# Two-layer block: the order of norm chains on VectorE, and of the two halves of a linear attention's output on TensorE

## What was changed

In `gla_out(1)` the state products run ahead of the score products, and each chunk's state products wait for that chunk's state alone (in `gla_out(0)` too, where scores stay first). The flag that opens the accumulation moves to the first state products, and the signal that a bank is ready moves to the last score product of that bank.

On VectorE the root for o_g moves to the place right after the sums of squares; the two low halves of the gate product that stood ahead of the two key squares move behind `k_r`; o_g's multiply moves between the keys' root and `k_r`; and the last low half of the output product moves from before the gating loop to behind it.

```diff
             def gla_out(tp):
                 both = [take(("go", l, tp, par)) for par in range(2)]
-                for par in range(2):
-                    pe.wait_ge(sems["gla_intra"], at("gla_intra", l, tp, par))
...
-                pe.wait_ge(sems["gla_state"], at("gla_state", l, 4 * tp + 3))
...
+                states_first = tp == 1
+                def from_scores():
+                    for par in range(2):
+                        pe.wait_ge(sems["gla_intra"], at("gla_intra", l, tp, par))
...
+                                if states_first and (tt, m) == (1, 1):
+                                    ins.then_inc(sems["psum_ready"], ready(("go", l, tp, par)))
+                def from_states():
                     for tt in range(2):
                         for cc in range(2):
                             ch = 4 * tp + 2 * tt + cc
                             if ch == 0:
                                 continue
+                            pe.wait_ge(sems["gla_state"], at("gla_state", l, ch))
+                            for m in range(2):
+                                for par in range(2):
...
+                                                           start=(states_first and tt == 0 and m == 0),
+                                                           stop=(not states_first and cc == 1), skip_group_check=True)
...
+                if states_first:
+                    from_states()
+                    from_scores()
+                else:
+                    from_scores()
+                    from_states()
...
-            mg_units = [u for u, _ in blocks[("mg", l)]]
+            rsqrt(16, 1.0 / GDV, STEP, ss=GLA_SS, to=GLA_RS)
             for b in range(2):
-                lo_until(mg_units[2 + b] + 1)
                 for t in range(T):
                     dve.wait_ge(sems["k_copied"], at("k_copied", l, b, t))
...
             rsqrt(16, 1.0 / QK, ("head_rs", "k", l))
+            dve.wait_ge(*dve.last)
+            v.tensor_tensor(o_g ... ALU.mult).then_inc(sems["og_norm"], dve.mark("og_norm", l))
             for b in range(2):
...                 # k_r
+            lo_until(blocks[("mg", l)][-1][0] + 1)
...                 # waits for the query copies
             rsqrt(16, 1.0 / QK, ("head_rs", "q", l), ss=QS, to=RQ)
-            lo_until(blocks[("wog", l, 0)][1][0])
-            rsqrt(16, 1.0 / GDV, STEP, ss=GLA_SS, to=GLA_RS)
-            dve.wait_ge(*dve.last)
-            v.tensor_tensor(o_g ... ALU.mult).then_inc(sems["og_norm"], dve.mark("og_norm", l))
             lo_until(blocks[("wog", l, 1)][1][0])
...                 # queries: gain, rotation
-            lo_until(blocks[("wog", l, 1)][1][0] + 1)
...                 # gating loop
             gla_lo(GH - 1)
+            lo_until(blocks[("wog", l, 1)][1][0] + 1)
```

More of the change, by code:

```diff
@@ L782, in gla_out @@
                 both = [take(("go", l, tp, par)) for par in range(2)]
-                for par in range(2):
-                    pe.wait_ge(sems["gla_intra"], at("gla_intra", l, tp, par))
-                    for tt in range(2):
[L786 to L790, removed]
-                pe.wait_ge(sems["gla_state"], at("gla_state", l, 4 * tp + 3))
-                for tt in range(2):
-                    for m in range(2):
+                states_first = tp == 1
+                def from_scores():
+                    for par in range(2):
+                        pe.wait_ge(sems["gla_intra"], at("gla_intra", l, tp, par))
+                        for tt in range(2):
+                            for m in range(2):
+                                h = 2 * m + par
+                                ins = nc.tensor.matmul(quarters(both[par], tt, m), quarters(intra[:, par, :], tt, m),
+                                                       v_g[:, 2 * tp + tt, h * P:(h + 1) * P],
+                                                       start=(not states_first and tt == 0 and m == 0),
+                                                       stop=states_first, skip_group_check=True)
+                                if states_first and (tt, m) == (1, 1):
+                                    ins.then_inc(sems["psum_ready"], ready(("go", l, tp, par)))
+                def from_states():
+                    for tt in range(2):
                         for cc in range(2):
@@ L797, in gla_out @@
                                 continue
[L798 to L804, removed]
+                            pe.wait_ge(sems["gla_state"], at("gla_state", l, ch))
+                            for m in range(2):
+                                for par in range(2):
+                                    r = HALVES[par]
+                                    ins = nc.tensor.matmul(quarters(both[par][HALVES[cc]], tt, m),
+                                                           qk_t[r, m, ch * 64:ch * 64 + 64], states[r, ch, m, :],
+                                                           start=(states_first and tt == 0 and m == 0),
+                                                           stop=(not states_first and cc == 1), skip_group_check=True)
+                                    if not states_first and (tt, cc, m) == (1, 1, 1):
+                                        ins.then_inc(sems["psum_ready"], ready(("go", l, tp, par)))
+                if states_first:
[4 more added lines that the diff above has]
+                    from_states()
             pe.wait_ge(sems["gla_kinv"], at("gla_kinv", l))
@@ L1885, in _ @@
             rsqrt(16, 1.0 / QK, ("head_rs", "k", l))
+            dve.wait_ge(*dve.last)
+            v.tensor_tensor(o_g[:, :, :].rearrange('p t (h d) -> p (t h) d', h=GH), o_g[:, :,
+                :].rearrange('p t (h d) -> p (t h) d', h=GH), st[:, GLA_RS:GLA_RS + 16].unsqueeze(2).to_broadcast([P,
+                16, GDV]), ALU.mult).then_inc(sems["og_norm"], dve.mark("og_norm", l))
             for b in range(2):
@@ L1896, in _ @@
             rsqrt(16, 1.0 / QK, ("head_rs", "q", l), ss=QS, to=RQ)
-            lo_until(blocks[("wog", l, 0)][1][0])
-            rsqrt(16, 1.0 / GDV, STEP, ss=GLA_SS, to=GLA_RS)
-            dve.wait_ge(*dve.last)
-            v.tensor_tensor(o_g[:, :, :].rearrange('p t (h d) -> p (t h) d', h=GH), o_g[:, :,
-                :].rearrange('p t (h d) -> p (t h) d', h=GH), st[:, GLA_RS:GLA_RS + 16].unsqueeze(2).to_broadcast([P,
-                16, GDV]), ALU.mult).then_inc(sems["og_norm"], dve.mark("og_norm", l))
             lo_until(blocks[("wog", l, 1)][1][0])
```

## What the kernel has to compute

```
h = rmsnorm(x);  z = h @ w_in            # g_q, g_k, g_v, g_lr, g_gate, c_q, c_kv, k_pe, m_gate
# linear attention, 4 heads, chunks of 64 tokens
a_intra = tril(q_dec @ k_inv.T);  o_intra = a_intra @ v
state'  = decay * state + k_end.T @ v;   o_inter = q_dec @ state
o_gla   = rmsnorm(o_intra + o_inter, gla_norm_g) * silu(g_gate)
# softmax attention, 4 heads
q  = rmsnorm(c_q) @ w_uq;  k_nope, v = rmsnorm(c_kv) @ w_ukv
q, k = rmsnorm(q), rmsnorm([k_nope, k_pe])   # then rope on the last 64
o_mla = softmax(causal(q @ k.T)) @ v * silu(m_gate)
x = x + [o_gla, o_mla] @ w_out
```

## Where the time went without the edit

| | |
|---|---|
| median of 3 executions | 744.28 us (744.22 to 750.15) |
| profiled execution | 740.19 us |
| its span, slowest core | 738.3 us (cores 731.8 to 738.3) |
| mean granted TensorE clock of the cores | 0.962 to 0.976 |
| TensorE matmul busy | 675.6 us, 91% |
| VectorE busy | 376.7 us, 51% |
| ScalarE busy | 313.7 us, 42% |
| GpSimd busy | 130.6 us, 18% |

### Its profile

How to read it: one execution, slowest core, us unless ns; L and a number is a source line. 1 busy time by engine, 2 the same in 40 slices (tenths; PEclk the granted TensorE clock), 3 DMA queues, 4 the chain that set the end, 5 groups by cost and what they waited for, 6 DMA issues and landing times.

```text
span 738.3 us, 9360 instructions; the slowest of 8 cores (731.8 to 738.3 us)
## 1 busy us (share of the span) xinstructions
PE 675.6 (91%) x3507; PEld 504.4 (68%) x3507; DVE 376.7 (51%) x827; ACT 313.7 (42%) x627; POOL 130.6 (18%) x85
## 2 busy tenths in 40 slices
PE   3999998996998989999989799797999999799984
PEld 2888787885855879987878684487785675534421
DVE  5894775395276460804537917646646444330003
ACT  4534265876065363135657625534345223221101
POOL 0955524000122034451410022000000000000000
PEclk9999999998999999999999899999898999989998
DMA  8813114021111014320323320446918999999993
GB/s 257 189 63 98 58 43 144 32 76 65 54 52 55 0 33 138 115 79 21 95 79 114 127 87 1 146 154 173 341 65 275 341 290 340 330 302 333 346 312 136
DMA packets 32719, 110.01 MB, mean 149 GB/s; under 512 B 4270, under 2 KB 5282, under 8 KB 32674
## 3 DMA queue, kind: packets, MB, share of 16 engines
q1 hardware_dynamic: 32674, 109.41, 46.3%
HBM read 109.13 MB, written 0.26 MB: 148 GB/s over the span
## 4 chain that ended last, share of the span: by engine, by line
PE 71%; DVE 16%; ACT 5%; DMA 3%; issue 3%; DVEq 0%; ACTq 0%
PE psum L657 41%; PE psum L900 12%; DMA w_ffn<-in_weights 3%; PE psum L918 3%; PE psum L621 2%; DVE w_lo L1506 2%; PE psum L853 2%; PE psum L686 2%; PE psum L687 2%; ACT w_hi L1104 2%; PE psum L688 2%; PE psum L855 2%; PE psum L875 1%; DVE states L1857 1%; DVE st L1545 1%
## 5 line engine op out<-in xcount | busy, mean ns | idle before, releaser
L2246 POOL TENSOR_TENSOR w_lo<-w_raw,w_hi 128x1024 fp32r<-128x1024 f32 (+3 forms) x43 | 99.5, 2335 | 267.0 <-ACT w_hi L1104 266.9
L657 PE MATMUL psum<-a_hl,w_hi 128*128 128x512 f32 (+2 forms) x480 | 140.0, 378 | 1.8 <-DVE a_hl L1564 1.7
L657 PE MATMUL psum<-w_hi,a_hl 128*128 128x512 f32 (+2 forms) x432 | 134.3, 392 | 2.4 <-DVE a_hl L1564 2.4
L657 PEld LDWEIGHTS psum<-w_hi,a_hl 128*128 128x128 f32 x432 | 94.6, 234 | 13.6 <-POOL w_lo L2246 1.8
L657 PEld LDWEIGHTS psum<-a_hl,w_hi 128*128 128x128 f32 x480 | 89.0, 194 | 18.3 <-DVE a_hl L1564 2.0
L657 PE MATMUL psum<-a_hl,w_lo 128*128 128x512 f32 (+2 forms) x240 | 90.5, 377 | 0.0
L657 PE MATMUL psum<-w_lo,a_hl 128*128 128x512 f32 (+2 forms) x216 | 84.4, 391 | 0.0
L1104 ACT ACTIVATE w_hi<-w_raw 128x1024 fp32r<-128x1024 f32 (+3 forms) x55 | 54.4, 1019 | 7.9 <-DMA w_raw<-in_weights 7.9
L657 PEld LDWEIGHTS psum<-w_lo,a_hl 128*128 128x128 f32 x216 | 50.5, 234 | 5.0
L657 PEld LDWEIGHTS psum<-a_hl,w_lo 128*128 128x128 f32 x240 | 46.7, 194 | 7.7
L2199 DVE TENSOR_TENSOR f_prod<-psum,f_silu 128x128 f32<-128x128 f32 x11 | 3.2, 292 | 66.9 <-ACT f_silu L1477 66.9
(11 more groups left out here) (383 smaller groups left out, 1256.9 us busy)
## 6 DMA issues: line engine op xcount, KB each, us to landing
w_raw<-in_weights SPq DMA_DIRECT2D x52, 512.0 KB, 3.9
w_rings<-in_weights SPq DMA_DIRECT2D x26, 512.0 KB, 15.1
a_raw<-in_weights SPq DMA_DIRECT2D x23, 512.0 KB, 15.3
w_late<-in_weights SPq DMA_DIRECT2D x22, 512.0 KB, 18.0
w_more<-in_weights SPq DMA_DIRECT2D x18, 512.0 KB, 18.6
w_ffn<-in_weights SPq DMA_DIRECT2D x11, 512.0 KB, 14.8
w_old<-in_weights SPq DMA_DIRECT2D x10, 512.0 KB, 11.6
w_temp<-in_weights SPq DMA_DIRECT2D x8, 512.0 KB, 13.9
```

The lines of the kernel that those rows point to most:

```text
L657: ins = nc.tensor.matmul(ps, lhs, rhs, start=(first and k == 0 and i == 0), stop=(final and k == total - 1 and i == 2))
L2246: g.tensor_tensor(w_lo[:, ring_row(u), 0:kk * n_], raw_view(u), w_hi[:, ring_row(u), 0:kk * n_].bitcast(F32), ALU.subtract).then_inc(sems[ ...
```

## On the chip

Faster: a run takes 2.7% less time than it did.

| | before | changed | ratio (95%) |
|---|---|---|---|
| median, 4 runs each | 745.46 us | 726.61 us | 0.973 (0.968 to 0.977) |
| profiled execution, span of its slowest core | 738.3 us (core 1) | 725.6 us (core 6) | |
| span of core 1 | 738.3 us | 716.6 us | |

18.85 us were won between the medians; 18.1 had been forecast. The two slowest cores of the changed kernel's profile, 6 and 7, ran at a mean granted clock of 0.957 where the others had 0.976 to 0.979. Rows of after are therefore those of core 1 too, so that they stand against the rows of before. It starts the linear attention 0.25 us earlier (119.41 for 119.66).

The account below looks back on a forecast made before the run. One chain from the squares of the keys to the output product, longer than the gate product meant to hide it, was the bound. First layer 8.8 plus second 9.3 gave 18.1 us, 744.3 to about 726; range 721.5 to 734.

Parts of the forecast that it names:

- The key chain and the loop: VectorE, first layer: key squares start near 133.0, so the gating loop starts at 163.9 instead of 171.99, 8.1 us.
- States first: TensorE, linear attention's second half: state products run in the 1.99 us hole before the scores, taking 1.0 us off the path.
- The waits taken at zero: TensorE's added waits for each chunk's state: bounded between zero and 0.2 us, taken as zero.
- The second layer's clock: Second half's scores took 3.50 us against 2.02; gain from running at full clock 0 to 1.5 us, taken as 0.3.
- the 0.9 that lies in the product behind it: Second layer's output product: its first 4 us ran at a clock of 0.77; 0.9 us expected back.
- o_g's norm: VectorE: o_g's 2.5 us root moves forward, right after the last reduction, into idle time, costing nothing.
- Rival 1: Clock falls during the transposes before the output product: some 3.5 us per layer lost, 733; chance 0.12.
- Rival 2: A place freed late makes a ScalarE high half late, holding the scaled queries: about 5 us won, 739; chance 0.06.
- Rival 3: Saturated transfers in the tail end at their own time and swallow the gain: 744; chance 0.06.
- Rival 4: VectorE reaches the gate product's third low half after TensorE does, in both layers: slower, 752 if 17 us late; chance 0.03.

Follow-up runs that it names:

- gate-low-half kernel: Changed kernel with the gate product's two low halves ahead of the two key squares again; 735.04 us, 0.988 of the kernel before.
- The candidate: Changed kernel with the key and value product's first half between the linear attention's halves, o_g's root behind the keys' root; 724.80 us, 0.964 of before.
- kernel with 4.9 us more: Changed kernel with four added VectorE operations, 4.9 us per layer, ahead of the gate product's low halves; 747.00 us, 0.978 of before.

## Afterwards

### Why the prediction was right, and where it was not

**The key chain and the loop: shown.** Counted from the first scores, the second key square, the scaled keys, the scaled queries and the loop came within 0.6 us of the times worked out, the loop (163.83 on before's scale, forecast 163.9) within 0.1 and the output product (170.7, forecast 171.0) within 0.4. One sum on the way is off by 0.3 us: 146.2 and 4.80 make 151.0, not 150.7; the scaled keys began at 145.65 on that scale. The gate-low-half kernel shows which move carries the first layer: one, with 7.7 of VectorE's 8.0 us. In the second layer it is worth 3.3 to 4.7 of 7.3 us, and the last low half of the output product 1.8.

**States first: 1.27 us for 1.0 in the first layer.** The waits taken at zero cost nothing that shows.

**The second layer's clock was under-sized.** I took 0.3 us, between bounds of 0 and 1.5, for the scores that ran slowly behind the first hole. States first removed the hole and 1.6 us with it, just outside these bounds. The layer stretch lost 10.1 us where my terms gave 8.4 without the 0.9 that lies in the product behind it. That one also came: its first 4 us ran at 1.00, not 0.77.

**The rest of the program doesn't pass a gain on unchanged.** Core 1 gave back 1.3 us in the middle, where 5 us ran at 0.66, and gained 3.5 more behind the second layer. There the kernel before ran at 0.81 for 30 us, the changed one for 13 (core 1, before, then after):
```profile
524.00:539.00 15.00, 15.00 (x88) 13.65 (x87) 12.76 (x25) 3.51 (x5) 0.00 (x0) 0.81 0.95 314
560.50:575.00 14.50, 14.50 (x69) 7.83 (x68) 8.16 (x25) 5.10 (x9) 0.00 (x0) 0.81 1.00 315
```
```profile
541.00:546.00 5.00, 5.00 (x28) 3.72 (x28) 4.24 (x14) 4.13 (x8) 0.00 (x0) 0.82 0.99 320
```
17 us less at 0.81 are up to 3 us, by my estimate from these rows, and no run shows that the change has a part in them. The saturated stretch set in some 20 us earlier (near 536 for 556), so the tail did shift with the computation; why the clock fell at 260 and not elsewhere stays open. Cores 6 and 7, each with six stretches of 13 to 15 us at 0.81, set the profiled time of 725.6. The two layer stretches won 19.4 us by their medians where the terms for them gave 17.2. That the whole, 18.85 us, lies so close to the sum of 18.1 is in part luck: a term too small, and losses of clock elsewhere that the sum didn't have.

**o_g's norm.** My chain named it as a link of the path, and the move as free. It was free both ways: it could have stayed.

**Rival 1, the clock in the transposes: did not occur.** 1.00 on all eight cores in both layers, through 7.7 to 7.8 us and 7.1 us with no other matmul.

**Rival 2, ScalarE's queue: did not occur, but the margin was 1.2 to 1.4 us.** My working had 150.7 less 148.1, 2.6 us, from a landing of 3.9 us, and followed only the first of the two places; between 140 and 156 us the transfers took 3.3 to 4.9, and it was the second place, with 4.8, that set the margin. The candidate walked into it with low halves 3.7 us later.

**Rival 3, the tail: did not occur.** The last long wait changed by 1.4 us at most on any core, down on five and up on two (19.0 to 20.9 us before, 19.2 to 20.7 after). **Rival 4, the late low half: did not occur.** Its slack was 7.6 us, where I had 7.7. But the 17 us that I named for a time of 752 don't follow: with low halves 9.96 us later the first layer already gave back all that was won there, because transfers and clock cost before that slack was used up.

### What to carry to other kernels

In an engine's queue, find the instruction that waits for another engine while finished input lies behind it: moving it was worth 7.7 us here in the first layer, drawing o_g's norm chain forward nothing. Ask of each moved instruction what it sets free: a split that looked 7.7 us early for its reader was 1.4 us early for the transfer into its place. Price a hole of TensorE with the matmuls behind it: holes of 1.99 and 2.34 us took 1.6 and 1.8 us of clock on top.

### What the runs showed of the hardware

**Transposes and the clock.** 64 float32 transposes of 128x128 ran from 162.62 to 170.41 with one break of 0.66 us, 0.11 us each, at a granted clock of 1.00. The Trainium skill, "TensorE: Matmul & The Clock Gate", section "Part 4: PE-mode transpose", says of transposes that they don't count as TensorE being busy in the same way as matmuls. By it the clock would have fallen; here it held, and the measurement decides.

**The same holes, two clocks.** In the kernel with 4.9 us more, cores 1 and 2 had nearly the same idle times in the transposes (1.61, 0.18, 0.77, 0.30 and 1.68, 0.18, 0.91, 0.76 us). Stretches of core 1, then of core 2:
```profile
170.00:173.00 3.00, 2.17 (x9) 1.80 (x10) 2.77 (x5) 2.65 (x5) 0.00 (x0) 0.50 0.00 0
```
```profile
169.00:172.00 3.00, 2.24 (x19) 2.00 (x20) 2.77 (x5) 2.73 (x6) 0.00 (x0) 1.00 0.00 0
```
Core 1 fell to the lower level and needed 13.22 us from o_g's transposes to the output product, core 2 stayed at 1.00 and needed 11.26. In the kernel before, the same hole of 1.97 to 2.01 us ahead of the scores was followed by a full clock on seven of eight cores in the first layer (8.04 us to the next product) and on one of eight in the second (9.62 to 9.68 on the others). So a hole of 2 us has no one price: 1.6 to 2 us of clock came on top of it or did not. The Trainium skill, "TensorE: Matmul & The Clock Gate", section "Part 1: The HAM clock gate (the "warmup" mystery)", says that how many matmuls run at the lower level differs from run to run of one kernel. Here it differs between the cores of one execution.
